# Reading the streamed operand of the split products from its last column to its first

### Which function is being tuned?

```python
# first block
mod = c @ w_ada + b_ada
proj = h @ w_in                                   # 1024 x 5120
y_conv = short_conv_branch(bg, cg, u, conv_w) @ w_proj_conv
y_attn = stick_breaking_attention(q, k, v) @ w_proj_attn
mix_out = merged @ w_out
ff = square(relu(h2 @ w_mlp_in)) @ w_mlp_out      # 1024 x 4096, 4096 x 1024
# second block
z = h @ w_in_2
x = x + concat([conv_out, nsa_out]) @ w_out_2
gate, up = split(h @ w_gate_up_2)                 # 1024 x 2*2816
x = x + (silu(gate) * up) @ w_down_2              # 2816 x 1024
```

### What was edited?

The last axis of the streamed operand and of the destination gets the step -1 at the three places where the split products are issued. Both are turned, so that each result stands at the same address in the bank as before. The loaded operand, the order of the instructions, the waits and all buffers stay as they are.

```diff
@@ passes (L596)
-                        i = e.matmul(dst, lhs, rhs, start=start and k == 0 and (m == 0 or second is not None) and n == 0,
+                        i = e.matmul(dst[:, ::-1], lhs, rhs[:, ::-1], start=start and k == 0 and (m == 0 or second is not None) and n == 0,
@@ projection (L773)
-                                    t = e.matmul(o[:, m * T:(m + 1) * T], wp[:, k, cut], ap[:, k, :],
+                                    t = e.matmul(o[:, m * T:(m + 1) * T][:, ::-1], wp[:, k, cut], ap[:, k, :][:, ::-1],
@@ token_product (L1082)
-                        i = e.matmul(outs[tt][:, 0:n_cols], ap[:, k0 + k, own_], wp[:, k, :],
+                        i = e.matmul(outs[tt][:, 0:n_cols][:, ::-1], ap[:, k0 + k, own_], wp[:, k, :][:, ::-1],
```

### Where does the old version spend its time?

One profiled execution on the slowest core, in us unless ns is written; L12 is line 12 of the kernel. 1 busy time (PEld: TensorE's weight loads), 2 busy tenths in 40 slices (PEclk: granted clock), 3 DMA queues, 4 the chain that ended last, 5 costly groups with the idle time before them and its releaser, 6 DMA issues.

```text
span 775.0 us, 13558 instructions
## 1 busy us (share of the span) xinstructions
PE 744.6 (96%) x5877; PEld 710.7 (92%) x5877; DVE 508.5 (66%) x609; ACT 369.5 (48%) x508; POOL 80.2 (10%) x76
## 2 busy tenths in 40 slices
PE   4899999999999999999999999999899999999996
PEld 4899999999999999999998999696599999999884
DVE  4998688687566777733435979964655756566361
ACT  3553444443545554534335364676654554444341
POOL 1500111003000000000005000004000222221001
PEclk9899999999999999999999979999799999999999
DMA  9989766886606676766551551524425565655511
GB/s 348 378 285 318 258 217 211 279 273 217 217 8 211 225 247 236 227 212 204 175 172 55 164 163 55 155 65 139 133 70 176 186 221 193 217 176 175 187 61 54
DMA packets 118335, 146.49 MB, mean 189 GB/s; under 512 B 4004, under 2 KB 103556, under 8 KB 118276
## 3 DMA queue, kind: packets, MB, share of 16 engines
q1 hardware_dynamic: 116912, 143.58, 56.1%
q10 hardware_dynamic: 1364, 2.05, 0.8%
HBM read 144.57 MB, written 1.05 MB: 188 GB/s over the span
## 4 chain that ended last, share of the span: by engine, by line
PE 85%; DVE 10%; DMA 2%; ACT 1%; issue 1%; POOLq 0%; SPq 0%; DVEq 0%; ACTq 0%
PE bank L596 65%; PE bank L1082 8%; PE bank L773 3%; DVE mod_acc L1504 2%; DVE w_lo L1512 2%; DVE wide L1827 2%; DMA raw<-in_w_ada 2%; DVE score L1911 1%; PE bank L656 1%; PE bank L633 1%; DVE neg_max L1893 1%; PE bank L892 1%; ACT w_hi L1121 1%; PE bank L642 1%; PE bank L951 1%; PE bank L875 1%
## 5 line engine op out<-in xcount | busy, mean ns | idle before, releaser
L1512 DVE TENSOR_TENSOR w_lo<-raw,w_hi 128x2048 fp32r<-128x2048 f32 x108 | 243.4, 2258 | 125.5 <-ACT w_hi L1121 125.3
L1121 ACT ACTIVATE w_hi<-raw 128x2048 fp32r<-128x2048 f32 x110 | 206.9, 1885 | 229.4 <-PE bank L596 186.0
L596 PE MATMUL bank<-act_hi,w_hi 128*128 128x256 f32 x816 | 229.4, 283 | 0.6 <-ACT act_hi L1278 0.3
L596 PE MATMUL bank<-act_lo,w_hi 128*128 128x256 f32 x816 | 227.2, 280 | 1.4 <-DVE act_lo L1803 0.7
L596 PE MATMUL bank<-act_hi,w_lo 128*128 128x256 f32 x816 | 223.2, 280 | 0.0
L596 PEld LDWEIGHTS bank<-act_hi,w_hi 128*128 128x128 f32 x816 | 154.0, 189 | 3.6 <-issue 3.2
L596 PEld LDWEIGHTS bank<-act_lo,w_hi 128*128 128x128 f32 x816 | 154.5, 189 | 2.3 <-DVE act_lo L1803 0.9
L596 PEld LDWEIGHTS bank<-act_hi,w_lo 128*128 128x128 f32 x816 | 151.3, 188 | 0.0
L596 PE MATMUL bank<-ffn_hi,w_hi 128*128 128x256 f32 x352 | 97.9, 278 | 0.0
L596 PE MATMUL bank<-ffn_hi,w_lo 128*128 128x256 f32 x352 | 97.3, 276 | 0.6 <-DVE w_lo L1512 0.6
L596 PE MATMUL bank<-ffn_lo,w_hi 128*128 128x256 f32 x352 | 97.2, 276 | 0.0
(11 more groups left out here) (275 smaller groups left out, 1104.0 us busy)
## 6 DMA issues: line engine op xcount, KB each, us to landing
raw<-in_w_in SPq DMA_DIRECT2D x31, 1024.0 KB, 6.1
raw<-in_w_ada SPq DMA_DIRECT2D x24, 1024.0 KB, 6.9
raw<-in_w_gate_up SPq DMA_DIRECT2D x22, 1024.0 KB, 5.1
raw<-in_w_mlp_in SPq DMA_DIRECT2D x16, 1024.0 KB, 5.4
raw<-in_w_mlp_out SPq DMA_DIRECT2D x16, 1024.0 KB, 5.4
raw<-in_w_down SPq DMA_DIRECT2D x10, 1024.0 KB, 5.0
raw<-in_w_out SPq DMA_DIRECT2D x8, 1024.0 KB, 6.7
raw<-in_w_proj_conv SPq DMA_DIRECT2D x2, 1024.0 KB, 6.0
```

Of the source, the lines that this page charges most:

```text
L596: i = e.matmul(dst, lhs, rhs, start=start and k == 0 and (m == 0 or second is not None) and n == 0, stop=stop and k == kt - 1 and n == 2, ...
L1121: e.activation(w_hi[slot][:, 0:kt * n_cols], raw[i % N_RAW][:, 0:kt * n_cols], ACT.Copy).then_inc(hi_split, 1)
L1512: e.tensor_tensor(w_lo[slot][:, 0:kt * n_cols], raw[i % N_RAW][:, 0:kt * n_cols], w_hi[slot][:, 0:kt * n_cols].bitcast(F32), ALU.subtract) ...
```

### How long did it take before?

| what | value |
|---|---|
| time, median of 3 runs | 771.15 us (770.76 to 774.13) |
| the profiled execution: its time, its span | 776.74 us, 775.0 us |
| mean granted TensorE clock | 0.98 of full |
| TensorE matmuls busy | 744.6 us (96%), 5877 instructions |
| VectorE, ScalarE, GpSimd busy | 508.5 (66%), 369.5 (48%), 80.2 us (10%) |
| matmuls of L596 | 4464 with 256 streamed columns, 48 with 36 |
| matmuls of L773 and L1082 | 192 with 256 columns, 264 with 512 |
| TensorE busy from 300 to 400 us | 100.00 us, granted clock 1.00 |
| loaded and moved by DMA | 146.49 MB, mean 189 GB/s |

### Faster or slower?

Slower: a run takes 1.6% more time than it did.

The change made the kernel slower: 787.03 us (784.09 to 787.34) against 772.64 us (770.76 to 776.25) for the kernel before, four executions each, a ratio of 1.0158 with a 95% interval of 1.0119 to 1.0197. The profiled executions have spans of 782.4 us after and 775.0 us before; the profiled one of the kernel before (776.74 us) was slower than its four, that of the kernel after (784.09 us) the fastest of its four, so the two spans differ by less than the medians do (14.4 us).

A forecast was written before the change was run, and what follows sets the result against it. The prediction took TensorE to bound the kernel. With 4656 x 118 ns and 264 x 229 ns unchanged, the change added 0, giving 771.5 us, with a range of 768 to 790 us.

The forecast's parts named there:

- TensorE bounds the kernel, and what the change adds to a matmul is added to the end.: Chain that ended last: 85% is TensorE's work, 76% the three changed lines, so added matmul time reaches the end almost in full.
- All 4656 matmuls with 256 columns start 118 ns apart.: 256-column split products: one start-to-start distance of 118 ns, used for all 4656 and expected to stay.
- The 0.43 ns for a column: Matmuls on TensorE: 111 ns for 256 more columns makes 0.43 ns each, a column in every 2.4 GHz cycle.
- the working that leaves 7 ns of a distance for other things: Matmul start-to-start distances: only about 7 ns of each was said not to be columns.
- If a falling run goes at the rate of a rising one, the sum is 0, and this is the likeliest case.: SBUF reads and PSUM writes of the split products: falling runs keep the rising rate, adding 0; within 0.5% had chance 0.58.
- the one given 0.38: Whole kernel: the outcome slower by over 0.5%, chance 0.38.
- the one given 0.58: Whole kernel: the outcome within 0.5% of the time before, chance 0.58.
- The mild form: Head of each of 4920 matmuls: a few nanoseconds more, 5 us per nanosecond; slower by over 0.5% had chance 0.38.
- If neighbours are moved in pairs only upwards, each column takes twice as long, and the kernel takes 1346 us.: SBUF and PSUM accesses: 4-byte pairing only for rising addresses, 575 us more; slower by over 0.5% had chance 0.38.

### Why the kernel got slower, and what of the prediction held

**The main cause.** The split products run at one of two paces when the streamed operand is read upwards: 256-column matmuls start 113.3 ns or 117.8 ns apart, at the full granted clock and without a wait. A falling read had the quick pace in none of the traces. With the falling read alone the kernel took 785.6 us against 773.58 (ratio 1.0155, 1.012 to 1.0191), with the falling write alone 773.75 us (1.0016, 0.9977 to 1.0055); the whole change had the ratio 1.0158. In the trace of the kernel before, 1730 matmuls (counted where three more follow without another between) ran at 113.3 ns, in that of the kernel after none, and the matmuls with 512 columns went from 229 to 233.3 ns. How much is lost depends on how much would have been quick: at 4.5 ns each, 1730 make 7.8 us, and the 2979 of an execution with swapped halves would make 13.4 us, to which the 512 columns add 1.1 us; by this estimate the measured 12.2 us (0.0158 x 772.64) lie between the two.

**"TensorE bounds the kernel, and what the change adds to a matmul is added to the end."** This held. TensorE had 85% of the chain before and has 89% after, and the time outside its matmuls stayed at 30 us. With read and write turned in the gate, up and down products alone, the sum from the paces was 4.7 + 1.2 = 5.9 us, and the kernel lost 5.6 us (3.4 to 7.8 by the interval).

**"All 4656 matmuls with 256 columns start 118 ns apart."** This step failed. It was read from 3 us of the timeline at 300 us and taken for all 4656. At 640 us of the same trace the distance is 113.3 ns: the window from 640 to 690 us has 443 matmuls, the one from 240 to 290 us 427. The page of the profile had a hint: the mean of a matmul was 276 to 278 ns in the groups of the feed-forward operand and 281 to 282 in those of the hidden one. With both paces seen, the question would have been which of them the change could take away. The 0.43 ns for a column was off for the same reason: it took 118 ns, a slow distance, from 229 ns, which goes with the quick one. Like with like, 256 more columns take 229.0 - 113.3 = 115.7 ns before and 233.3 - 117.8 = 115.5 ns after, 0.45 ns for each, and the working that leaves 7 ns of a distance for other things does not stand.

**"If a falling run goes at the rate of a rising one, the sum is 0, and this is the likeliest case."** This failed, and with it the sum: the falling read cost 0.0155 of the time, the falling write nothing. The median left the forecast of 771.5 us by 15.5 us, and the outcome was the one given 0.38, not the one given 0.58. The range of 768 to 790 us held it, since it had room for a few nanoseconds for each matmul. That the loss fell into that room is in part luck. The mild form that was named, some nanoseconds at the head of each matmul and 5 us for every nanosecond, had the right size: the loss of 12.2 us is 2.5 ns for each of 4920. But it is no even cost. In the traces it is 4.5 ns where the quick pace had been (4.3 ns with 512 columns), 2.2 ns more at some 200 places, and nothing elsewhere.

**"If neighbours are moved in pairs only upwards, each column takes twice as long, and the kernel takes 1346 us."** This fell. The stretches at 117.8 ns before are at 117.8 ns after, and a column takes the same 0.45 ns read downwards as read upwards. With the falling write alone the distances were 113.3 and 229.0 ns, as before.

**Not the number of crossings, but the order.** With groups of four columns (16 bytes) falling and rising inside, in the read and the write, the kernel took 786.05 us, as much as with every column falling. The Trainium skill, "SBUF — State Buffer", in "Specifications (TRN2)", gives 16-byte lines, each of which needs at least two hits for full bandwidth, and a penalty for each crossing to a new line. A falling read of 4-byte columns has the same four hits in a line and as many crossings as a rising one, so by that rule it would have cost nothing. The measurement decides: the order in which the lines follow each other counts too. A write that falls column by column cost nothing, 773.75 against 773.58 us, and read and write with their halves swapped took 773.0 us. The Trainium skill, "PSUM — Partial Sum Buffer", in "Specifications (TRN2)", has lines of 8 bytes and says that any access that is not contiguous slows matmuls significantly. If a step of -1, or one jump in a write, counts as not contiguous, these two runs do not bear it out, and the measurement decides here too.

**What stays open.** Why a stretch runs at 113.3 or 117.8 ns is not known. The pace changes only where another instruction or a pause cuts in. Three traces have a rising read throughout: that of the kernel before, that with the falling write alone and that with swapped halves. In all three the gate and up products were quick. The first feed-forward product of the first block was slow in two and quick with swapped halves, and the second was slow in all three but for its first 14 us in the last. Nor is it known what in the read bars the quick pace. Every kernel that lost it had many steps back in each read (15 or more for 256 columns), the one that kept it had one. How many it takes was not tried between 1 and 15, and no run has jumps that lead upwards, so that any frequent break would do it, and not only one downwards, is not shut out. That the next weight tile is read at the same time and gets in its way is possible and was not tested.

### What carries over to other kernels?

Let the streamed operand of a matmul be read upwards; where a result has to be turned round, turn the write, which is free here (773.75 against 773.58 us), as is a single jump back in the read (773.0 us). Where the array never idles, take the distance between starts from several stretches, or count the matmuls in equal windows all along the kernel, before one number is used for all: 4.5 ns in 118, lost by part of the matmuls, were 1.6% of the whole time here, and no view of waits shows them. And set the sizes of a sum beside more than one execution: here two executions of the same instructions ran a stretch at different paces, 342 and 356 matmuls in 40 us.

### What had not been expected of the hardware

- Equal matmuls without a pause between them start 113.3 or 117.8 ns apart, at one granted clock, and keep their pace for up to 874 matmuls. With a falling read they also settle at 120 ns in some stretches (216 places after, 7 before), three quarters of them in products whose weight columns stream.
- With rising reads the pace of an early stretch is not fixed: from 140 to 180 us, two executions of the same instructions had 342 and 356 matmuls. The three traces with a rising read have 1730, 2522 and 2979 quick places at spans of 775.0, 773.1 and 769.1 us, but they are of three kernels, one execution each. The granted clock scatters the time too: the slowest of 19 executions of the kernel before (780.03 us) had a mean of 0.967, the fastest (769.13 us) 0.984.
- Read and write in falling groups of 64 bytes were the worst for 512 columns: 238 ns, against 233.3 ns falling throughout and 229 ns rising.
